# The inverse root of an attention's head norm: exponential and logarithm on ScalarE, or root and reciprocal on two engines

## The diff under test

ScalarE computes the inverse root itself, as exp(-0.5 * ln(mean + eps)), in two activations in place with a wait between them (`step`); VectorE's reciprocal goes. All else, the order of each engine's list too, stays.

```diff
             def head_root(s):
                 act.wait_ge(oms_done, s + 1)
-                act.activation(PS[:, 6 + s % 2, :], PS[:, 6 + s % 2, :], ACT.Sqrt, bias=EPS_C).then_inc(oroot, 1)
+                r = PS[:, 6 + s % 2, :]
+                step(act.activation(r, r, ACT.Ln, bias=EPS_C))
+                act.activation(r, r, ACT.Exp, bias=ZERO_C, scale=-0.5).then_inc(oroot, 1)
...
                 r = PS[:, 6 + s % 2, :]
                 dve.wait_ge(oroot, s + 1)
-                step(dve.reciprocal(r, r))
                 for i in range(HPG):
```

## What the kernel has to compute

```python
def head_rmsnorm(h, n_heads, g):
    B, S, W = h.shape
    h32 = h.astype(jnp.float32).reshape(B, S, n_heads, W // n_heads)
    h32 = h32 * lax.rsqrt(jnp.mean(h32 * h32, axis=-1, keepdims=True) + NORM_EPS)
    return (h32.reshape(B, S, W) * g.astype(jnp.float32)).astype(h.dtype)
...
    a_out = nsa_attention(q, k_c, v_c, k_s, v_s, k_w, v_w, g_nsa, cmp_pos_k, cmp_w1_k, cmp_w2_k, cmp_pos_v, cmp_w1_v, cmp_w2_v)
    a_out = head_rmsnorm(a_out.astype(h.dtype), NSA_HEADS, nsa_out_g)
...
    return jnp.concatenate([a_out, hm, c], axis=-1) @ w_out
```

## The kernel as it stood

| what | value |
|---|---|
| time, median of 3 runs | 1415.66 us (1415.53 to 1416.2) |
| the profiled execution's own time | 1415.79 us |
| its span | 1414.0 us |
| TensorE matmul busy | 1197.9 us (85%) |
| VectorE busy | 492.0 us (35%) |
| ScalarE busy | 253.3 us (18%) |
| the chain that ended last | TensorE 54%, DMA 43%, VectorE 1%, ScalarE 1% |

### Profiler output for the unedited kernel

The page is one execution under the profiler, slowest core; times in us unless marked ns, Lnnn a source line. Parts: engine busy times, 40 slices in busy tenths (PEclk is TensorE's granted clock), DMA queues, the critical chain, the costliest instruction groups (busy, mean ns, idle before and its releaser), DMA issues.

```text
span 1414.0 us, 18072 instructions
## 1 busy us (share of the span) xinstructions
PE 1197.9 (85%) x7497; PEld 707.3 (50%) x7497; DVE 492.0 (35%) x1020; ACT 253.3 (18%) x628; POOL 20.1 (1%) x88
## 2 busy tenths in 40 slices
PE   8999999999999998669599958769587695876977
PEld 7999999776568753233244314224142241422422
DVE  5599997663866421111010210111101111011113
ACT  3001111534500221011111102002020020200212
POOL 2000000000010000000000000000000000000001
PEclk9999999999999999879999988989899798897988
DMA  9958577430654899999999999999999999999996
GB/s 302 322 180 166 152 161 239 119 93 27 180 119 183 358 423 425 429 427 427 429 427 429 426 427 428 428 429 426 428 427 428 428 427 428 427 428 428 427 427 278
DMA packets 133827, 479.35 MB, mean 339 GB/s; under 512 B 48012, under 2 KB 105840, under 8 KB 108272
## 3 DMA queue, kind: packets, MB, share of 16 engines
q1 hardware_dynamic: 127104, 477.58, 86.7%
q10 hardware_dynamic: 6640, 0.58, 0.4%
HBM read 476.05 MB, written 2.10 MB: 338 GB/s over the span
## 4 chain that ended last, share of the span: by engine, by line
PE 54%; DMA 43%; DVE 1%; ACT 1%; issue 1%; ACTq 0%; DVEq 0%
DMA ring<-in_expert_w_up_dram 36%; PE PS L1149 14%; PE PS L1490 10%; DMA spare<-in_expert_w_up_dram 7%; PE PS L1298 5%; PE PS L1191 3%; PE PS L1477 3%; PE PS L1275 2%; PE PS L1683 2%; PE PS L1468 1%; PE PS L1693 1%; PE PS L1141 1%; PE PS L972 1%; PE PS L1210 1%; PE PS L1554 1%; PE PS L1250 1%
## 5 line engine op out<-in xcount | busy, mean ns | idle before, releaser
L1490 PE MATMUL PS<-ring,XG 128*32 128x512 f32 x1296 | 224.4, 736 | 143.8 <-DMA ring<-in_expert_w_up_dram 104.5
L1490 PEld LDWEIGHTS PS<-ring,XG 128*32 128x32 f32 x1296 | 57.3, 131 | 271.1 <-issue 268.0
L3166 DVE TENSOR_TENSOR hTe<-PS,sg 128x128 f32<-128x128 f32 (+1 forms) x31 | 9.9, 319 | 347.1 <-ACT sg L2272 346.9
L2982 DVE TENSOR_TENSOR x<-PS,x 128x1024 f32<-128x1024 f32 x41 | 50.2, 1224 | 210.0 <-PE PS L1571 208.7
L2259 ACT ACTIVATE Hs<-PS 128x512 f32<-128x512 f32 x30 | 17.9, 597 | 463.0 <-PE PS L1490 349.2
L1477 PE MATMUL PS<-ring,XG 128*64 128x512 f32 x192 | 84.6, 594 | 18.3 <-DMA ring<-in_expert_w_up_dram 15.1
L1571 PE MATMUL PS<-Y,SW 128*128 128x512 f32 (+2 forms) x176 | 90.7, 627 | 1.5 <-ACT ro L2368 1.5
L1490 PE MATMUL PS<-spare,XG 128*32 128x512 f32 x208 | 68.7, 820 | 26.7 <-DMA ring<-in_expert_w_up_dram 26.6
L1479 PE MATMUL PS<-ring,XG 128*64 128x512 f32 x192 | 85.0, 595 | 0.0
L1468 PEld LDWEIGHTS PS<-sel,xn 128*128 128x128 f32 x640 | 75.3, 191 | 12.9 <-issue 12.7
L1149 PE MATMUL PS<-hT,ring 128*128 128x128 f32 x672 | 78.8, 275 | 0.0
(11 more groups left out here) (512 smaller groups left out, 1564.9 us busy)
## 6 DMA issues: line engine op xcount, KB each, us to landing
ring<-in_expert_w_up_dram SPq DMA_DIRECT2D x53, 2048.0 KB, 23.7
ring<-in_expert_w_gate_dram SPq DMA_DIRECT2D x53, 2048.0 KB, 27.1
ring<-in_expert_w_down_dram SPq DMA_DIRECT2D x51, 2048.0 KB, 26.6
ring<-in_w_in_dram SPq DMA_DIRECT2D x17, 2048.0 KB, 10.6
spare<-in_expert_w_gate_dram SPq DMA_DIRECT2D x9, 2048.0 KB, 25.5
spare<-in_expert_w_up_dram SPq DMA_DIRECT2D x8, 2048.0 KB, 23.5
spare<-in_expert_w_down_dram SPq DMA_DIRECT2D x8, 2048.0 KB, 27.6
ring<-in_w_in_dram SPq DMA_DIRECT2D x16, 512.0 KB, 7.3
```

Source lines behind the costliest of these rows:

```text
L1490: mm = pe.matmul(PS[r:r + 32, 0, :], gathered_rows(q, 4 * c + j)[:, column:column + 32], weight_rows(slots[u], 4 * (c % 2) + j), start=(c ...
L2982: dve.tensor_tensor(y, new, old, ALU.add).then_inc(sc_added, 1)
```

## Timing with the edit

New time over old: 1.0022, so close to no change.

| | before | after |
|---|---|---|
| median of 16 runs each | 1415.62 us (1415.29 to 1416.26) | 1418.74 us (1417.58 to 1420.57) |
| after / before | | 1.0022, 95% interval 1.0015 to 1.0029 |
| the profiled execution's own time, its span | 1415.79 us, 1414.0 us | 1419.57 us, 1417.8 us |
| VectorE busy | 492.0 us | 478.9 us |
| ScalarE busy | 253.3 us | 264.7 us |

The kernel is slower by 3.1 us, although VectorE has 13.1 us less to do. The times after lie in two groups of eight, 1417.58 to 1418.30 us and 1419.17 to 1420.57 us; the median falls between them, and this trace is from the upper one. The prediction's range, 1415.0 to 1419.2 us, holds the median; "within 0.2%", to which it gave a chance of 0.76, is missed by a hair: the ratio is 1.0022, with an interval that reaches down to 1.0015.

The account below looks back on a forecast made before the run. The prediction took the mixer's end as bound by TensorE, with ScalarE handing it operands. It summed 0.75 + 0.5 = +1.25 us, up to 0.4 us more at the router, most arriving at the end: 1417.0 us, range 1415.0 to 1419.2 us.

Parts of the forecast that it names:

- Nothing gained from VectorE: Four VectorE inverses removed, 13.4 us in all: none found on the chain, one beside TensorE's work, the last two beside projection parts.
- The place: Second step's root at the mixer's end: its pair holds back the copies at 366.74 us, so TensorE starts 0.75 us later.
- This takes exponential and logarithm from one table in this order: All four roots on ScalarE: one table set serves logarithm then exponential, so no load between them was counted.
- The copies' delay: Copies of turned probabilities after the second step's root, at 366.74 us: TensorE gets them 0.75 us later.
- counter-case: Each exponential needs its own load: second step's copies wait 2.03 us, kernel ends near 1418.9 us; slower by over 0.2%: 0.18.
- The second activation and the step: In each root on ScalarE: activations of 0.66 us each, plus a step between them of about 0.1 us.
- The mLSTM root's reload: mLSTM root at 378.41 us must load its table, 1.28 us, pushing the copy at 378.93 us about 0.5 us past TensorE's need.
- The router's reload: Router's square root also reloads its table: up to 0.4 us more, with expert transfers starting later by as much.
- likeliest case: Second step 0.75 us plus mLSTM root 0.5 us, up to 0.4 us more at the router; within 0.2%: chance 0.76.

## Afterwards

### Why the prediction was right about the place and wrong about the table

The main cause of the 3.1 us (1415.62 to 1418.74 us) is a table load of 1.28 us between the logarithm and the exponential of the second attention step, in front of copies that TensorE waits for. With that root alone put back to square root and inverse the kernel took 1415.99 us, beside 1416.18 us for the kernel before, timed with it; with both functions from one table, loaded by hand ahead of the wait, 1417.46 us; as it is, the changed kernel took 1420.01 us there. With one table the copies of that step came 1.28 us earlier in the trace.

- **Nothing gained from VectorE: right.** The prediction found none of the four inverses (3.36 us each) on the chain of waits. VectorE's busy time fell by 13.1 us and the kernel got slower; with three of the four inverses gone and the second step put back it took what it took before (1415.99 and 1416.18 us).
- **The place: right.** It held that of the four roots only the second stands ahead of copies TensorE needs. The three other steps in the new form, with a load for each function, cost nothing measurable (the 1415.99 us above).
- **"This takes exponential and logarithm from one table in this order": the step that failed.** The trace has a load in front of each of the four logarithms and of each of the four exponentials. The copies' delay was set at 0.75 us; it measured 1.90 us (4.10 us in place of 2.20 us from the mean-square matmul to TensorE's second turn of tiles). The prediction's own counter-case, a load for each exponential and 2.03 us, is what happened. That its 1418.9 us lies so close to the median is luck in part: it has no term for the clock, and the median falls between two groups of times, where none of the 16 runs lies. The Trainium skill, "ScalarE: Activation LUTs", section "Table sets: the hidden batching unit", says that one set has both functions and counts one load for a logarithm followed by an exponential. The run with that set loaded by hand agrees: no load between them, a delay of 0.62 us. The changed kernel's trace, where nobody asks for that set, differs: one load for each of the two.
- **The second activation and the step: right, a little large.** The pair was set at 0.66 us and 0.1 us for the step, an estimate for which it gave no row. With one table the exponential starts 0.03 us after the logarithm's end, and the copies come 0.62 us later than before.
- **The mLSTM root's reload: near in size, only in part by the path named.** The prediction let the load hold back one copy by 0.5 us. With the square root's table loaded early and all else as changed, 0.71 us came back (20.41 to 19.70 us to the output projection). TensorE waited 0.19 us for that copy; it waited 0.24 us more for VectorE's work on the root's result, on the way to the mLSTM result, which the prediction left out.
- **The router's reload: right in size, not in cause.** The prediction allowed up to 0.4 us for a load in front of the router's square root, and the logits' first operation did come 0.34 us later (2.64 us behind the last turned tile in place of 2.30 us). With the table loaded early the 0.34 us stayed. With the second root put back, where the router's root still loads its table, it was 2.39 us. What delays that operation isn't known.
- **TensorE's clock: not foreseen.** The longer wait leaves TensorE idle for 2.37 us where it was 0.39 us. Behind it the granted clock fell to half, in whole or in part from 370 to 374 us, in one trace of the changed kernel and not in another of the same program. That costs 1.57 us between the two (21.98 and 20.41 us to the output projection). The times form two groups, about 2.0 us apart in their means (1417.97 and 1420.00 us), which fits this in part; only one trace of each was taken, and those two executions differ by 0.82 us. That the clock behind this wait makes the groups in every run is inferred. A rival stays open: the clock fell at the router in the traces of two of the experiments, where filler products took 5.64 us in place of 3.94 us. With one table the idle was 1.09 us, the clock stayed full in the second step of its trace, and none of 11 runs reached the upper group.

So the sum of the prediction for its likeliest case, +1.25 us and up to 0.4 us more, is near what the kernel with one table shows: +1.28 us in the median, with a ratio of 1.0008 whose interval (0.9999 to 1.0017) still holds no change, and 1.34 us in its trace up to the output projection (19.13 and 17.79 us). The real change adds the load, 1.28 us, and, if the groups are the clock's, its 1.6 us in about half of the executions.

The trace of the kernel before held a warning to which the prediction gave little weight. In the mLSTM's gates an exponential (L1988) and a logarithm (L1990) follow each other directly, in the other order, and each has its own load:

```profile
126.63 1.28 ACT L1988 ACT_TABLE_LOAD   x1
...
128.24 1.28 ACT L1990 ACT_TABLE_LOAD   x1
```

That doesn't settle the order logarithm first, but it shows that the set with both wasn't taken there.

### What to carry to other kernels

Before an activation function is added, look up in the trace what table stands in the engine then, what the next function needs, and whether the load can run under a wait: a load ahead of a waiting instruction was free here, one between two dependent activations cost its full 1.28 us. Work taken from an engine with slack gained nothing here (13.1 us of VectorE's time), and work given to the engine that feeds the bottleneck lost time, though only where that engine waited for it. When times split into two groups, compare a trace of each before a median is believed.

### What the runs showed of the hardware that was not expected

The same program with the same idle of TensorE (2.37 us) kept the full granted clock in one execution and fell to 0.50 in another, from 371 to 373 us. The clock also fell at the router, where TensorE was busy with filler products (matmuls whose result nothing uses), in the traces of two of the experiments: with one table and with the second root put back. Stretches of the latter (us, length, busy time of each engine, then granted clock, DMA share, GB/s):

```profile
486.00:488.00 2.00, 2.00 (x12) 1.50 (x12) 1.05 (x8) 1.01 (x2) 0.00 (x0) 0.80 0.93 385
488.00:490.00 2.00, 2.00 (x3) 0.67 (x2) 1.89 (x12) 0.00 (x0) 0.00 (x0) 0.50 1.01 430
```

There the filler products took 5.64 us in both, in place of 3.94 us in the kernel before, and the execution shown took 1417.32 us where the median of its kernel is 1415.99 us.
